# Sample values of the retention heads: rounded and rest parts stacked in one stationary tile

### What is the reference?

```python
h = _rms(x, ln)
proj = h @ w_in
...
v = proj[..., 2 * dq:2 * dq + dv].reshape(B, L, RET_HEADS, RET_DV)   # 4 heads of 512
...
scores = jnp.einsum('bihd,bjhd->bhij', qc, kc) * dmask[None]
inner = jnp.einsum('bhij,bjhe->bihe', scores, vc)
cross = jnp.einsum('bihd,bhde->bihe', qc, s) * q_dec
s_new = s * c_dec + jnp.einsum('bjhd,bjhe->bhde', kc * k_dec, vc)
```

### What was edited?

For the sample tokens alone, the stationary tile holds the 32 tokens four times: their rounded part in columns 0 to 31 and 64 to 95, their rest in columns 32 to 63 and 96 to 127. Two passes go over the weights, one over `w_hi` and one over `w_lo`. Rows 0 to 31 of the result are then the rounded part's sum and rows 32 to 63 the rest's, and what reads them adds the two: the repeating matmul and the samples' score matmul now contract over 64 rows. GpSimd builds the tile once at the start, in four copies of 128 partitions x 256 elements, in an unused part of an existing buffer. The sums of squares of the sample tokens are repeated four times by one more VectorE operation, so that each row has its factor. The second pass also brings in the product lo*lo.

```diff
@@ -232,6 +232,7 @@
         k_masked = pr_hi[:, 4:8, :].rearrange("p k t -> p (k t)")[:, 0:B * DK].rearrange("p (b d) -> p b d", b=B)
         stacks = pr_lo[:, 4:8, :].rearrange("p k t -> p (k t)")
         v_stack, k_stack = stacks[:, 0:DV], stacks[:, DV:DV + DK]
+        x_rows = stacks[:, DV + DK:DV + DK + KT * P].rearrange("p (k c) -> p k c", k=KT)
         q_fac, neg_sink = sb("q_fac", [P, 80]), sb("neg_sink", [P, NG - G_SINK])
         small = sb("small", [P, 64])
         ps = ctx.enter_context(nc.psum_tensor("ps", [P, 8, 512], F32))
@@ -245,7 +246,7 @@
         stat_mm, stat_sqrt, rstd_done = sem("stat_mm"), sem("stat_sqrt"), sem("rstd_done")
         sq_ready, gp_chain, v_chain, a_chain = sem("sq_ready"), sem("gp_chain"), sem("v_chain"), sem("a_chain")
 
-        x_in, x_squared, dec_in = [sem(f"x_in{k}") for k in range(KT // 2)], sem("x_squared"), sem("dec_in")
+        x_in, x_squared, dec_in, x_rows_done = [sem(f"x_in{k}") for k in range(KT // 2)], sem("x_squared"), sem("dec_in"), sem("x_rows_done")
         v_sum, v_evac, v_centred = sem("v_sum"), sem("v_evac"), sem("v_centred")
         qk_evac, out_evac = sem("qk_evac"), sem("out_evac")
         krep_done, ktr_done, scores_done = sem("krep_done"), sem("ktr_done"), sem("scores_done")
@@ -299,7 +300,7 @@
         v_cen = ar(A_VC, NCH, DV)
         k_tok = ar(A_KTOK, NCH, DK)
         o_t, gate_t, osq = ar(A_O, 4, SEQ), ar(A_GATE, 4, T), ar(A_V, 4, SEQ)
-        ss_t = arena[0:32, A_SS:A_SS + 32]
+        ss_t = arena[0:64, A_SS:A_SS + 32]
         s_slot = lambda i: ar(A_STATES + 2 * DV * (i % S_SLOTS) if i % S_SLOTS < 4 else A_STATES2 + 2 * DV * (i % S_SLOTS - 4), 2, DV)
         s_uses = lambda s: len(range(s, RH * B, S_SLOTS))
         q_strip = ar(A_QS, 2, QSW)
@@ -314,6 +315,7 @@
         v_sums = small[:, 0:8]
         so_sum, so_var = small[0:32, 8:9], small[0:32, 9:10]
         k_rep = ar(A_TMP, 2, P)
+        sample_sums = ar(A_Q, KT, T)[:, 3, 0:P]
         k_st = arena[:, A_TMP + 256:A_TMP + 512]
         ofs_st, w_st = (0, 256, 384, 640), (256, 128, 256, 128)
         st = lambda J: arena[:, A_ST + ofs_st[J]:A_ST + ofs_st[J] + w_st[J]]
@@ -481,6 +483,15 @@
                                      start=(k == 0 and i == 0), stop=(k == KT - 1 and i == 2))
             return last
 
+        def sample_values(pe, bank, slot, start_k, n_k):
+
+            for kk in range(n_k):
+                k = start_k + kk
+                for w in (w_hi, w_lo):
+                    last = pe.matmul(ps[:, bank, :], x_rows[:, k, :], w[:, slot, kk * DV:(kk + 1) * DV],
+                                     start=(k == 0 and w is w_hi), stop=(k == KT - 1 and w is w_lo))
+            return last
+
         def stats_mm(pe, r, tok_major):
 
             pe.wait_ge(sumsq_done, r + 1)
@@ -488,7 +499,8 @@
                 last = pe.matmul(ps[:, 6 + s, 0:HT], ones, sqsum[:, s * HT:(s + 1) * HT], start=True, stop=True)
             if tok_major:
                 for t in range(5):
-                    last = pe.matmul(ps[:, 6, 300 + t:301 + t], sqsum[:, tok(t)], ones[:, 0:1], start=True, stop=True)
+                    sums = sample_sums if r == 0 and t == 0 else sqsum[:, tok(t)]
+                    last = pe.matmul(ps[:, 6, 300 + t:301 + t], sums, ones[:, 0:1], start=True, stop=True)
             last.then_inc(stat_mm, 1)
 
         def sqrt_ahead():
@@ -523,6 +535,10 @@
             gp.dma_start(arena[:, A_COS:A_COS + 2 * T], A["rope_ret"]).then_inc(table_in, 16)
             gp.dma_start(dec, A["dec"][0]).then_inc(dec_in, 16)
             nc.gpsimd.memset(q_strip, 0.0).then_inc(qs_zero, 1)
+            for part, (xs, done) in enumerate(((xg_hi, xg_hi_done), (xg_lo, xg_lo_done))):
+                gp.wait_ge(done, KT)
+                for at in (32 * part, 32 * part + 64):
+                    nc.gpsimd.tensor_copy(x_rows[:, :, at:at + NS_TOK], xs[:, :, 0:NS_TOK].bitcast(F32)).then_inc(x_rows_done, 1)
 
             def sumsq(r, k):
 
@@ -949,7 +965,11 @@
                             pe.wait_ge(out_evac, (one.times(4) + OUT_BIAS).v)
                         if kb == 0 and t == 2:
                             pe.wait_ge(qk_evac, (one.times(2) + 2).v)
-                        last = token_product(pe, V_BANKS[t], 0, t, (kb,), 2, DV, xg, 2 * kb, 2)
+                        if t == 0:
+                            pe.wait_ge(x_rows_done, 4)
+                            last = sample_values(pe, V_BANKS[t], kb, 2 * kb, 2)
+                        else:
+                            last = token_product(pe, V_BANKS[t], 0, t, (kb,), 2, DV, xg, 2 * kb, 2)
                         if kb == 3 and t < 4:
                             last.then_inc(v_sum, 1)
                     last.then_inc(blocks, 1)
@@ -970,12 +990,12 @@
                             for d in range(2):
                                 pe.matmul(ps[:, bank, col:col + w_st[J]], k_t[:, d, tok(J + 1)], q_t[:, d, NS_TOK + P * J:NS_TOK + P * J + w_st[J]], start=(d == 0), stop=(d == 1))
                         for d in range(2):
-                            last = pe.matmul(ps[0:32, SS_BANK, SS_COL:SS_COL + 32], k_t[:, d, 0:NS_TOK], q_t[:, d, 0:NS_TOK], start=(d == 0), stop=(d == 1))
+                            last = pe.matmul(ps[0:64, SS_BANK, SS_COL:SS_COL + 32], k_rep[:, d, 0:2 * NS_TOK], q_t[:, d, 0:NS_TOK], start=(d == 0), stop=(d == 1))
                         last.then_inc(scores_done, 1)
 
                 pe.wait_ge(masked_done, (one + 1).v)
                 pe.wait_ge(v_evac, (one.times(5) + 1).v)
-                pe.matmul(ps[:, VREP_BANK, :], cst[0:32, C_REP4:C_REP4 + P], v_tok(0)[0:32, :], start=True, stop=True).then_inc(vrep_mm, 1)
+                pe.matmul(ps[:, VREP_BANK, :], cst[0:64, C_REP4:C_REP4 + P], v_tok(0)[0:64, :], start=True, stop=True).then_inc(vrep_mm, 1)
 
                 pe.wait_ge(v_evac, (one.times(5) + 5).v)
                 def prompt_state(J0):
@@ -1081,7 +1101,7 @@
                         pe.wait_ge(cross_evac, (one + 1).v)
                     if (c, k) == (1, 2):
 
-                        pe.matmul(ps[0:32, SO_BANK, :], ss_t, v_tok(0)[0:32, :], start=True, stop=False)
+                        pe.matmul(ps[0:32, SO_BANK, :], ss_t, v_tok(0)[0:64, :], start=True, stop=False)
                         pe.matmul(ps[0:32, SO_BANK, :], sel_h, cross, start=False, stop=True).then_inc(so_done, 1)
                     if (c, k) == (3, 1):
                         pe.wait_ge(so_normed, (one + 1).v)
@@ -1439,6 +1459,8 @@
             dve.wait_ge(x_squared, KT)
             ch.link(tt(xsq[:, 0:4, :], xsq[:, 0:4, :], xsq[:, 4:8, :], ALU.add))
             ch.link(tt(xsq[:, 0:2, :], xsq[:, 0:2, :], xsq[:, 2:4, :], ALU.add))
+            by_four = lambda ap: ap[:, 0:NS_TOK].unsqueeze(1).broadcast_to([P, 4, NS_TOK])
+            tt(sample_sums.rearrange("p (r t) -> p r t", r=4), by_four(xsq[:, 0, :]), by_four(xsq[:, 1, :]), ALU.add)
             tt(sqsum[:, :], xsq[:, 0, :], xsq[:, 1, :], ALU.add).then_inc(sumsq_done, 1)
             split_lo(dve, Index(3))
             cos_r, sin_r = ar(A_COS, T), ar(A_SIN_T, T)
@@ -1490,7 +1512,7 @@
                     bank, col = S_AT[J]
                     tt(st(J), ps[:, bank, col:col + w_st[J]], dec[:, 0:w_st[J]], ALU.mult)
                 tt(q_dec, q_t[:, :, NS_TOK + 256:T], dec[:, 256:SEQ].unsqueeze(1).broadcast_to([P, 2, 256]), ALU.mult)
-                tt(ss_t, ps[0:32, SS_BANK, SS_COL:SS_COL + 32], cst[0:32, bass.ds(h * 32 + C_TS, 32)], ALU.mult).then_inc(masked_done, 1)
+                tt(ss_t, ps[0:64, SS_BANK, SS_COL:SS_COL + 32], cst[0:64, bass.ds(h * 32 + C_TS, 32)], ALU.mult).then_inc(masked_done, 1)
                 split_lo(dve, n + 6)
 
                 dve.wait_ge(v_evac, (one.times(5) + 5).v)
@@ -1977,7 +1999,7 @@
     c[:, C_ONES:C_ONES + P] = 1
     c[:, C_ONES32:C_ONES32 + P] = (p[:, None] // 32 == p[None, :] // 32)
     c[:, C_BM8:C_BM8 + 4] = (p[:, None] // 8 == np.arange(4)[None, :])
-    c[0:32, C_REP4:C_REP4 + P] = (p[0:32, None] == p[None, :] % 32)
+    c[0:64, C_REP4:C_REP4 + P] = (p[0:64, None] % 32 == p[None, :] % 32)
     for h in range(RH):
         for J in range(NCH):
             c[:, C_KDEC + 4 * h + J] = np.exp(lg[h] * (SEQ - 1 - (P * J + p))) / 16
@@ -1986,7 +2008,8 @@
         i = np.arange(32)
         c[:, C_SEL + 32 * h:C_SEL + 32 * h + 32] = (p[:, None] % 32 == i[None, :]) * np.exp(lg[h] * (i % TD + 1))[None, :]
         rel = i[None, :] - i[:, None]
-        c[0:32, C_TS + 32 * h:C_TS + 32 * h + 32] = np.where((rel >= 0) & (i[None, :] // TD == i[:, None] // TD), np.exp(lg[h] * np.maximum(rel, 0)) / 16, 0)
+        within = np.where((rel >= 0) & (i[None, :] // TD == i[:, None] // TD), np.exp(lg[h] * np.maximum(rel, 0)) / 16, 0)
+        c[0:64, C_TS + 32 * h:C_TS + 32 * h + 32] = np.tile(within, (2, 1))
     c[:, C_BMASK:C_BMASK + B] = (p[:, None] % 32 // TD == np.arange(B)[None, :])
     c[:, C_EPS] = 1e-6
     k = np.arange(P)
```

### What does the profiler show before the change?

How to read it: one execution, slowest core, us unless ns; L and a number is a source line. 1 busy time by engine, 2 the same in 40 slices (tenths; PEclk the granted TensorE clock), 3 DMA queues, 4 the chain that set the end, 5 groups by cost and what they waited for, 6 DMA issues and landing times.

```text
span 1584.1 us, 27578 instructions
## 1 busy us (share of the span) xinstructions
PE 1521.6 (96%) x11425; PEld 1426.3 (90%) x11425; DVE 951.6 (60%) x1302; ACT 549.8 (35%) x853; POOL 123.5 (8%) x111
## 2 busy tenths in 40 slices
PE   7999999999999899999999999988789999999997
PEld 7779978978987799999999999887689999999997
DVE  6447437436635788547746667564558854763763
ACT  5233133123223453323323254453445322322331
POOL 0000001001000110000000031351221000000001
PEclk9999999999999899999999999998999999999999
DMA  6346217216323222223232242111112323223223
GB/s 238 114 146 238 94 61 266 94 60 229 130 68 131 109 81 107 67 93 106 80 107 80 79 151 71 58 41 54 41 41 80 107 76 114 77 79 120 68 79 110
DMA packets 50153, 164.05 MB, mean 104 GB/s; under 512 B 5265, under 2 KB 6609, under 8 KB 50033
## 3 DMA queue, kind: packets, MB, share of 16 engines
q1 hardware_dynamic: 41888, 134.56, 24.9%
q0 software_dynamic: 6416, 24.93, 4.3%
q10 hardware_dynamic: 1760, 3.31, 0.6%
HBM read 141.35 MB, written 23.46 MB: 104 GB/s over the span
## 4 chain that ended last, share of the span: by engine, by line
PE 82%; DVE 8%; ACT 3%; issue 3%; POOL 1%; DMA 1%; ACTq 0%; DVEq 0%; POOLq 0%
PE ps L466 42%; PE ps L1145 13%; PE ps L480 8%; PE ps L1045 6%; PE ps L1334 3%; DVE arena L1424 2%; PE ps L984 2%; PE ps L993 1%; DVE w_lo L454 1%; PE ps L1030 1%; PE ps L1015 1%; PE ps L1001 1%; PE ps L1297 1%; PE ps L1325 1%; DVE rstd L515 1%
## 5 line engine op out<-in xcount | busy, mean ns | idle before, releaser
L449 ACT ACTIVATE w_hi<-w_raw 128x1024 fp32r<-128x1024 f32 x180 | 188.5, 1054 | 387.7 <-PE ps L466 233.7
L454 DVE TENSOR_TENSOR w_lo<-w_raw,w_hi 128x1024 fp32r<-128x1024 f32 x172 | 212.9, 1240 | 68.7 <-ACT w_hi L449 67.5
L466 PE MATMUL ps<-xg_hi,w_hi 128*128 128x272 f32 x1024 | 213.6, 290 | 8.9 <-DVE xg_lo L1430 7.8
L466 PE MATMUL ps<-pr_hi,w_hi 128*128 128x272 f32 x992 | 210.6, 291 | 6.9 <-DVE pr_lo L1424 3.3
L466 PE MATMUL ps<-xg_hi,w_lo 128*128 128x272 f32 x1024 | 212.4, 289 | 0.0
L466 PE MATMUL ps<-xg_lo,w_hi 128*128 128x272 f32 x1024 | 211.7, 288 | 0.0
L466 PE MATMUL ps<-pr_hi,w_lo 128*128 128x272 f32 x992 | 209.9, 291 | 0.0
L466 PE MATMUL ps<-pr_lo,w_hi 128*128 128x272 f32 x992 | 209.1, 290 | 0.0
L1424 DVE TENSOR_TENSOR x<-x,ps 128x544 f32<-128x544 f32 (+2 forms) x112 | 69.8, 635 | 185.1 <-PE ps L466 174.9
L466 PEld LDWEIGHTS ps<-xg_hi,w_hi 128*128 128x128 f32 x1024 | 161.6, 189 | 12.2 <-DVE w_lo L454 7.8
L466 PEld LDWEIGHTS ps<-pr_hi,w_hi 128*128 128x128 f32 x992 | 158.9, 190 | 9.8 <-DVE pr_lo L1424 5.2
(11 more groups left out here) (253 smaller groups left out, 2937.0 us busy)
## 6 DMA issues: line engine op xcount, KB each, us to landing
w_raw<-in_w SPq DMA_DIRECT2D x180, 512.0 KB, 3.6
arena<-in_w SPq DMA_DIRECT2D x40, 512.0 KB, 4.4
arena<-in_state SPq DMA_DIRECT2D x32, 512.0 KB, 4.7
out_st_s<-arena POOLq DMA_DIRECT2D x32, 512.0 KB, 4.1
x<-in_x ACTq DMA_DIRECT2D x4, 544.0 KB, 6.0
out_y<-x POOLq DMA_DIRECT2D x8, 272.0 KB, 2.3
out_st_p<-arena SPq DMA_DIRECT2D x4, 512.0 KB, 2.8
arena<-in_dec POOLq DMA_DIRECT2D x4, 256.0 KB, 2.9
```

Source lines behind the costliest of these rows:

```text
L449: nc.scalar.activation(w_hi[:, n.c % 4, :], w_raw[:, n.c % 2, :], ACT.Copy).then_inc(w_hi_done, 1)
L454: nc.vector.tensor_tensor(w_lo[:, n.c % 4, :], w_raw[:, n.c % 2, :], w_hi[:, n.c % 4, :].bitcast(F32), ALU.subtract).then_inc(w_lo_done, 1)
L466: last = pe.matmul(ps[:, 2 * bank_pair + s, 0:HT], w_of(w, k), xm[:, k, s * HT:(s + 1) * HT], start=(k == 0 and w == 0 and xi == 0), stop= ...
```

### How long did it take before?

| what | value |
|---|---|
| median of 3 runs | 1586.63 us (1585.53 to 1588.42) |
| span of the profiled execution | 1584.1 us |
| TensorE busy (matmul) | 1521.6 us, 96% |
| VectorE busy | 951.6 us, 60% |
| ScalarE busy | 549.8 us, 35% |
| GpSimd busy | 123.5 us, 8% |
| chain that ended last, TensorE's part | 82% |
| chain, the values' product (line 480) | 8% |
| mean granted TensorE clock | 0.981 |

### What was expected?

The prediction took TensorE to bound the kernel where the change acts. Dropped matmuls -7.5 us, the start +0.2 and a head's tail +0.2 summed to -7.1 us, so 1579.5 us, range 1577.6 to 1581.9 us.

### Did it help?

New time over old: 0.9954, so close to no change.

| what | before | after |
|---|---|---|
| median, 4 runs each | 1586.14 us (1585.53 to 1588.42) | 1580.18 us (1579.34 to 1581.26) |
| span of the profiled execution | 1584.1 us | 1579.2 us |
| device time of the profiled execution | not kept apart | 1581.01 us |
| TensorE busy, matmuls | 1521.6 us, 11425 | 1513.2 us, 11393 |

The ratio of after to before is 0.9954, with a 95% interval from 0.9942 to 0.9965; the medians are 5.96 us apart, the two profiled spans 4.9 us. Exactly 32 matmuls are gone, and TensorE's busy time fell by 8.4 us.

The account below looks back on a forecast made before the run.

Parts of the forecast that it names:

- 8 matmuls fewer in each head, where TensorE is the bound: Heads' values product: TensorE runs unbroken, busy all 35.00 us, so time taken off its matmuls should come off the end.
- 32 in all, so 32 x 0.234 = 7.5 us: Values product of the heads: one of three sample passes dropped, 8 matmuls a head at 0.234 us each, saving 7.5 us.
- The start: Start of the kernel: GpSimd's four copies may share memory access with VectorE, costing 0 to 0.6 us, 0.2 likely.
- the slack: Start: about 2 us between VectorE's sums of squares and TensorE's reading at 24.42 us hides the extra VectorE operation.
- The deadline for the copies: Start: GpSimd's four copies have until about 45 us, where the first values matmul was said to start.
- Contracting over 64 rows instead of 32 should cost nothing visible: Repeating and score matmuls: they keep their number and streamed columns, so the longer contraction adds no visible time.
- A head's tail, 0.2 us of the gain lost: End of a head: handoffs through ScalarE and VectorE expected to move earlier with TensorE; 0.2 us of gain lost there.
- Hold back the first values matmul by over 7.5 us: Start: GpSimd's copies slow VectorE's chain, ending at about 1588 us; chance of slower by over 0.2% was 0.02.

### Why was the prediction right, and where a step of it missed?

Two names first. The statistics matmuls add up the sums of squares at the start. The repeating matmul copies the samples' values to four places behind the four blocks of values of a head, and so marks the end of that stretch.

- **The main cause: 8 matmuls fewer in each head, where TensorE is the bound.** The forecast held that the change drops 32 matmuls of 0.234 us from an unbroken run of TensorE work. In the second, third and fourth head the values stretch became 1.78 to 1.81 us shorter. With half of each state that is reloaded left out, in the kernel with three passes and in the one with two, no wait for such a reload (a refill) is left, and there each of these heads, from one repeating matmul to the next, gives 1.84 to 1.86 us: the lead grew to 6.08 us at the fourth head's values (0.78 us of it from the start) and was 5.4 us at the end of the span. With two passes in the third and fourth head alone the kernel was 3.8 us faster (ratio 0.9976, interval 0.9964 to 0.9987), against 16 x 0.234 = 3.7 us. This carries the measured 5.96 us. The time came out at 1580.18 us where 1579.5 us was forecast, and some of that closeness is luck: the gain was 1.1 us smaller than forecast, but the kernel before measured 1586.14 us and not the 1586.63 us that the forecast was taken from.

- **The step that missed: "32 in all, so 32 x 0.234 = 7.5 us".** The first head's share of it, 8 x 0.234 = 1.9 us, did not come off: with the same additions, the stretch from the statistics matmuls to the end of that head's values took 50.21 us with two passes there and 50.09 us with three. Only 24 matmuls, 5.6 us, remain. The forecast read an unbroken run of TensorE work in a later head and counted it for all four; in the first it is broken. In the middle of the first of four blocks of values TensorE waits for VectorE, which rotates the keys, until about 45 us. VectorE's chain from the statistics matmuls to there takes 20.5 us in all eight traces, whatever TensorE does meanwhile. So the two matmuls dropped ahead of that wait only make it longer, 2.2 to 2.7 us against 1.7 us.
The eight traces agree on this but for one. Besides before and after there are the kernel with all additions and three passes in every head; two kernels with two passes in two heads only; the kernel before and the changed one with half of each refilled state not loaded, which acts only after this stretch; and a second trace of the changed kernel. The time from the statistics matmuls to the repeating matmul at the end of the first head's values, and what stood in between:

| kernel | passes, first head | wait for the keys | 18 matmuls after it | statistics to repeating matmul |
|---|---|---|---|---|
| before | 3 | 2.0 us | 5.97 us | 51.52 us |
| additions alone | 3 | 1.7 us | 4.45 us | 50.09 us |
| two passes in third and fourth head | 3 | 1.7 us | 4.43 us | 50.08 us |
| half of each refill, three passes | 3 | 1.7 us | 4.45 us | 49.98 us |
| after | 2 | 2.2 us | 5.99 us | 50.19 us |
| two passes in first and second head | 2 | 2.3 us | 6.00 us | 50.21 us |
| half of each refill, changed | 2 | 2.3 us | 6.01 us | 50.22 us |
| after, second trace | 2 | 2.7 us | 6.81 us | 51.01 us |

The kernel before is the odd one: three passes, and yet the slow stretch, since in that execution TensorE had done its first half of the block sooner and waited 2.0 us (0.82 was its granted clock over those 9 us). So the trace that the forecast was made from hid the loss: set beside it, the changed kernel seems to gain 1.3 us in this head. That the longer wait is what brings the slow stretch is read from this table, one trace of each kernel and two of the changed one; no run held the wait and changed nothing else. With two passes the work ahead of the wait is also less, ten matmuls in place of twelve; the kernel before, slow with twelve, speaks for the wait. And as it shows that three passes can have the slow stretch too, how often each kernel has it is not known, so the first head may give more than nothing on average. A slow stretch also stands ahead of the wait in all eight traces, behind 3.1 us of idleness; it costs nothing there, because TensorE then waits for VectorE anyway.

- **The start: a loss of 0 to 0.6 us allowed for GpSimd's copies, 0.2 likely.** There is none that shows. All additions with three passes kept measured 1587.74 us against 1587.59 us (ratio 1.0003, interval 0.9991 to 1.0015). The changed kernel's statistics matmuls came 0.85 us later than before's, but without any addition they once came at 25.45 us and with all of them at 24.67 us. What moves them is how long TensorE's first products run at the slow pace: starts of pairs 0.45 us apart until 10.7 us in the kernel before, until 12.5 us after the change, 1.8 us longer at half pace for 0.85 us of delay. VectorE's sums were ready at 22.38 us (21.66 + 0.72), 2.9 us ahead of their use, so the slack was there as argued; it is not always as large, for in the changed kernel with half of each refill it was 0.5 us. The deadline for the copies was misread: the first values matmul starts at 38.61 us in the kernel before, and what stands at about 45 us is the second half of its block. The copies were done at 14.94 us after the change, so nothing hung on it.

- **"Contracting over 64 rows instead of 32 should cost nothing visible".** So it was: the repeating matmul, which does that, stayed at 1.05 us. What cost a little were the samples' matmuls of keys and queries, which contract over as many rows as before but make 64 result rows in place of 32: 0.35 us in place of 0.24 us, 0.1 us a head and 0.4 us in all. The forecast put this at nothing. With the additions alone it was 132.59 us from the third head's repeating matmul to the fourth's, against 132.48 us before.

- **A head's tail, 0.2 us of the gain lost.** This was too small in some executions, and for a reason that the forecast did not have: it thought of the handoffs through ScalarE and VectorE. At the state update TensorE waits for a refill that a transfer out and one in must precede, about 10 us together. The wait was 0.6 to 1.2 us in the first head with three passes, 1.1 to 1.7 us with two, and in the other heads none in nine with three passes and 0.9 to 1.4 us in three of nine with two (kernels with whole refills). With half of each refill left out no wait was left, and the kernel with three passes became 1.9 us faster (ratio 0.9988, interval 0.9977 to 0.9998). Set beside one another, the profiled executions before and after show the toll: from the first head's repeating matmul to the second's the lead grew by 1.01 us and on to the third's by 0.72 us, where 1.85 us was due, and on to the fourth's, with no wait, by 1.85 us. Whether the change makes such waits likelier stays open: with the refills halved the change gains 6.46 us, with whole refills 5.96 us in one set of runs and 7.0 us in another by the medians, which does not tell them apart.

- **"Hold back the first values matmul by over 7.5 us", about 1588 us.** The way to end slower did not come about. Its sum was loose: 7.5 us of delay against this gain gives 1586.8 us, and 1588 us would take nearly 9 us.

By these parts the gain is 3 x 1.85 = 5.6 us and nothing from the first head, 1.5 us short of the 7.1 us forecast; the measured 5.96 us lies between. The rest of the difference is within what single executions vary by: the part behind the fourth head's values, which the change hardly touches, took between 1108.8 and 1111.8 us in the eight traces, and one kernel's runs spread over 1583.53 to 1593.45 us.

### What carries over to other kernels?

Matmuls dropped from an unbroken run of TensorE come off the end one for one, at the spacing of their starts. Where a wait for another engine stands inside the run, what is dropped ahead of it lengthens the wait, and a longer wait can cost again behind it, in a stretch at half clock; so take the copies of a loop one by one, and do not multiply the steady one by all. And a single trace can hold such a stretch by chance: three other kernels with the same three passes there took 50.0 to 50.1 us where the kernel before had taken 51.5 us.

### What did the runs show of the hardware that was not expected?

- Half a microsecond of idleness more, 2.2 in place of 1.7 us, went with 18 matmuls that took 1.5 us longer behind it. The slow pace did not always begin with the resumption: after the change TensorE resumed at 45.77 us at the full pace and turned slow at 46.80 us, while in the kernel before it resumed slow at 44.93 us.
- In the first microseconds the granted clock reads 1.00 while pairs of 272-column matmuls start 0.45 us apart, against about 0.25 us later. There the starts tell the pace, and the clock's record does not.
- Of GpSimd's four copies, the first two, beside a busy VectorE, spanned 2.85 us after the change, and the other two, with VectorE idle, 0.74 us. In the other traces the first two spanned 1.32 to 2.65 us. VectorE paid less: its rest of weights beside the copies took the usual 1.23 us after the change, but 1.41 us in the kernel with two passes in the third and fourth head. Spans on GpSimd are rough. The Trainium skill, "GPSIMD Engine Reference", section "1. Specifications", lists the memory interfaces as shared with VectorE, with contention when VectorE reads two inputs from the memory; these traces agree, for GpSimd's side in each and for VectorE's clearly in one.
